# One step of a hybrid decoder on eight cores: the first tile's delta-rule recurrence laid beside the second tile's chain, its setup beside the first, and the chain's PSUM passes and signals rearranged

### What is the reference?

```python
def layer(x, ...):
    y, ... = mixer_block(rmsnorm(x, norm_mix_g), ...)   # w_in -> retention and delta rule -> w_a, w_b -> w_out
    x = x + y
    x = x + cross_attn(rmsnorm(x, norm_x_g), mk, mv, w_xq, w_xo)     # 256 memory tokens, 4 heads
    x = x + swiglu(rmsnorm(x, norm_ffn_g), w_gate, w_up, w_down)     # d_ff 2816
...
# gated delta rule, one chunk, per head
a   = jnp.where(strict, kk * gamma * beta, 0.0)
sol = lax.linalg.triangular_solve(a + eye, rhs, lower=True, unit_diagonal=True)
u, w = sol[..., :dv], sol[..., dv:]
v_new = u - w @ s
o = (qc * exp(g)) @ s + qk @ v_new
s = exp(g_last) * s + (kc * exp(g_last - g)).T @ v_new
```

### What does the change do?

- Rounds: the second tile's `setup` moves beside the first tile's `chain`, two rounds behind its start; the first tile's `rec` moves beside the second tile's `chain`, one round behind. The stage in which they ran together is gone. Only the second tile's `rec` stays alone.
- Buffers: the tiles PTg, KtG and VtG become one for each `tau`, and the waits for them look one block back instead of one tile. The room in SBUF comes from `dynamic_dma_scratch_size=8192`.
- Levels: in levels 1 and 2 VectorE goes through bank pair `a` and then `b`, while ScalarE goes through `b` and then `a`. In levels 0 and 3 each product takes one bank instead of two.
- Merging steps: the matmuls of the two products are issued one product after the other with a signal after each (`v_mm`, `v_mm2`), and the stage that follows waits for `v1` and `v2` separately.
- In block 0, VectorE's step on the samples' delta-rule state moves ahead of a `yield`.

The diff, with context cut, and without the renaming of tiles in `rec` and the table of semaphores:

```diff
...
@@ -192,6 +192,13 @@
+
+def behind(n, gen):
+
+    for _ in range(n):
+        yield
+    yield from gen
@@ -229,7 +236,7 @@
     for _ in range(2):
-        nc = bass.Bass("TRN2", target_bir_lowering=False)
+        nc = bass.Bass("TRN2", target_bir_lowering=False, dynamic_dma_scratch_size=8192)
         first = write_program(nc, first)
@@ -458,9 +465,10 @@
         V1s, V2s = N0, N0T
-        TTf = sbt("TTf", [128, 1024]); PTg = sbt("PTg", [128, 1024])
+        TTf = sbt("TTf", [128, 1024]); PTgT = [sbt(f"PTg{i}", [128, 1024]) for i in range(2)]
         QTdT = [sbt(f"QTd{i}", [128, 1024]) for i in range(2)]
-        KtG = sbt("KtG", [128, 1024]); VtG = sbt("VtG", [128, 1024])
+        KtGT = [sbt(f"KtG{i}", [128, 1024]) for i in range(2)]; VtGT = [sbt(f"VtG{i}", [128, 1024]) for i in range(2)]
+        PTg, KtG, VtG = PTgT[0], KtGT[0], VtGT[0]
         rtl = sbt("rtl", [128, 1024]); vnw = sbt("vnw", [128, 1024])
@@ -824,7 +832,6 @@
                                                  op0=ALU.mult, op1=ALU.add).then_inc(*K.to("s_sr", (b, h)))
-                yield
                 if b < NS:
@@ -1498,7 +1506,6 @@
             gsm, key = gsmT[tau], (blk, tau)
-            before = tau_before(blk, tau) if key != (0, 0) else None
             b = K.bank(("su", key))
@@ -1512,12 +1519,17 @@
             yield
-            if before:
-                E.wait_ge("sgm", (before, 1))
+            if blk:
+                E.wait_ge("sgm", ((blk - 1, tau), 1))
             E.e.activation(out=gsm[:, 40:48], in_=h3(GBm[:, :])[:, :, 127], func=AF.Copy).then_inc(*K.to("su_gl", key))
...
+
+        def lv_half(key, l, a):
+
+            b = K.bank(key) * 512
+            return h4(PS[:, b:b + 1024])[:, :, a, :] if l in (1, 2) else h3(PS[:, b:b + 512])
@@ -1543,17 +1555,18 @@
                 else:
-                    E.wait_ge("lv_cb", (key, l - 1))
+                    E.wait_ge("lv_ca", (key, l - 1))
                     if l > 1:
...
                 lo, hi = ((0, 128), (0, 256), (0, 256), (128, 256))[l]
-                ba = E.take(("la", key, l), 2, "lv_ca" if l < 3 else "lv_a", (key, l))
-                bb = E.take(("lb", key, l), 2, "lv_cb" if l < 3 else "lv_b", (key, l))
+                n = hi - lo
+                ba = E.take(("la", key, l), n // 128, "lv_ca" if l < 3 else "lv_a", (key, l))
+                bb = E.take(("lb", key, l), n // 128, "lv_b" if l else "lv_cb", (key, l))
                 for hh in range(4):
...
                     wb = WB[g][:, hh * 256: hh * 256 + 256]
-                    E.e.matmul(PS[:, ba * 512 + hh * 256 + lo: ba * 512 + hh * 256 + hi], lhsT=wb[:, 0:128], rhs=wa[:, lo:hi], start=True, stop=True)
-                    ins = E.e.matmul(PS[:, bb * 512 + hh * 256 + lo: bb * 512 + hh * 256 + hi], lhsT=wa[:, 0:128], rhs=wb[:, lo:hi], start=True, stop=True)
+                    E.e.matmul(PS[:, ba * 512 + hh * n: ba * 512 + (hh + 1) * n], lhsT=wb[:, 0:128], rhs=wa[:, lo:hi], start=True, stop=True)
+                    ins = E.e.matmul(PS[:, bb * 512 + hh * n: bb * 512 + (hh + 1) * n], lhsT=wa[:, 0:128], rhs=wb[:, lo:hi], start=True, stop=True)
                 ins.then_inc(*K.to("lv_mm", (key, l)))
@@ -1566,18 +1579,20 @@
                     ins = E.e.matmul(pb(b1, 128, hh * 128), lhsT=MO[g][l][:, hh * 128:(hh + 1) * 128], rhs=WA[g][:, hh * 256 + 128: hh * 256 + 256], start=True, stop=True)
-                    if not last:
+                ins.then_inc(*K.to("v_mm", (key, l)))
+                if not last:
+                    for hh in range(4):
                         ins = E.e.matmul(pb(b2, 128, hh * 128), lhsT=MOT[g][l][:, hh * 128:(hh + 1) * 128], rhs=WB[g][:, hh * 256 + 128: hh * 256 + 256], start=True, stop=True)
-                ins.then_inc(*K.to("v_mm", (key, l)))
+                    ins.then_inc(*K.to("v_mm2", (key, l)))
                 yield
                 E.wait_ge("v1", (key, l))
-                if not last:
-                    E.wait_ge("v2", (key, l))
                 b3 = E.take(("x1", key, l), 1, "ttf" if last else "x_a", key if last else (key, l))
...
                     ins = E.e.matmul(pb(b3, 128, hh * 128), lhsT=WB[g][:, hh * 256 + 128: hh * 256 + 256], rhs=V1s[g][:, hh * 128:(hh + 1) * 128], start=True, stop=True)
-                    if not last:
+                if not last:
+                    E.wait_ge("v2", (key, l))
+                    for hh in range(4):
                         ins = E.e.matmul(pb(b4, 128, hh * 128), lhsT=WA[g][:, hh * 256 + 128: hh * 256 + 256], rhs=V2s[g][:, hh * 128:(hh + 1) * 128], start=True, stop=True)
@@ -1591,10 +1606,12 @@
             if before:
-                E.wait_ge("mo", (before, 2)); E.wait_ge("rec_mm", before)
+                E.wait_ge("mo", (before, 2))
+            if blk:
+                E.wait_ge("rec_mm", ((blk - 1, tau), g))
             E.e.tensor_tensor(out=N0[g][:, :], in0=pb(K.bank(("kk", key))), in1=GBm[:, sl], op=ALU.mult).then_inc(*K.to("n0", key))
-            E.e.tensor_tensor(out=PTg[:, sl], in0=pb(K.bank(("qk", key))), in1=D1[:, sl], op=ALU.mult).then_inc(*K.to("ptg", key))
-            E.e.tensor_tensor(out=h3(KtG[:, sl]), in0=h3(pbb(K.bank(("kt", key)), 512)), in1=gsm[:, 32 + g * 4:36 + g * 4].unsqueeze(2).to_broadcast([128, 4, 128]),
+            E.e.tensor_tensor(out=PTgT[tau][:, sl], in0=pb(K.bank(("qk", key))), in1=D1[:, sl], op=ALU.mult).then_inc(*K.to("ptg", key))
+            E.e.tensor_tensor(out=h3(KtGT[tau][:, sl]), in0=h3(pbb(K.bank(("kt", key)), 512)), in1=gsm[:, 32 + g * 4:36 + g * 4].unsqueeze(2).to_broadcast([128, 4, 128]),
                               op=ALU.mult).then_inc(*K.to("ktg", key))
@@ -1616,11 +1633,12 @@
                     continue
-                pva = h4(PS[:, K.bank(("la", key, l)) * 512: K.bank(("la", key, l)) * 512 + 1024])
-                pvb = h4(PS[:, K.bank(("lb", key, l)) * 512: K.bank(("lb", key, l)) * 512 + 1024])
+                pva, pvb = lv_half(("la", key, l), l, 1), lv_half(("lb", key, l), l, 1)
                 E.wait_ge("lv_mm", (key, l))
-                E.e.tensor_tensor(out=wav[g][:, :, 1, :], in0=pva[:, :, 1, :], in1=wav[g][:, :, 1, :], op=ALU.add).then_inc(*K.to("lv_a", (key, l)))
-                E.e.tensor_tensor(out=wbv[g][:, :, 1, :], in0=pvb[:, :, 1, :], in1=wbv[g][:, :, 1, :], op=ALU.add).then_inc(*K.to("lv_b", (key, l)))
+                E.e.tensor_tensor(out=wav[g][:, :, 1, :], in0=pva, in1=wav[g][:, :, 1, :], op=ALU.add).then_inc(*K.to("lv_a", (key, l)))
+                if l < 3:
+                    E.wait_ge("lv_cb", (key, l))
+                E.e.tensor_tensor(out=wbv[g][:, :, 1, :], in0=pvb, in1=wbv[g][:, :, 1, :], op=ALU.add).then_inc(*K.to("lv_b", (key, l)))
             for l in range(3):
@@ -1638,9 +1656,9 @@
             E.wait_ge("ktg", key)
-            if before:
-                E.wait_ge("rtl", before)
-            E.e.activation(out=VtG[:, sl], in_=pbb(K.bank(("kt", key)), 512, 512), func=AF.Copy).then_inc(*K.to("vtg", key))
+            if blk:
+                E.wait_ge("rtl", ((blk - 1, tau), g))
+            E.e.activation(out=VtGT[tau][:, sl], in_=pbb(K.bank(("kt", key)), 512, 512), func=AF.Copy).then_inc(*K.to("vtg", key))
             yield
@@ -1650,22 +1668,20 @@
                     continue
-                pva = h4(PS[:, K.bank(("la", key, l)) * 512: K.bank(("la", key, l)) * 512 + 1024])
-                pvb = h4(PS[:, K.bank(("lb", key, l)) * 512: K.bank(("lb", key, l)) * 512 + 1024])
+                pva, pvb = lv_half(("la", key, l), l, 0), lv_half(("lb", key, l), l, 0)
                 E.wait_ge("lv_mm", (key, l))
+                if not l:
+                    E.wait_ge("wa", (key, 1)); E.wait_ge("wb", (key, 1))
+                E.e.activation(out=wbv[g][:, :, 0, :], in_=pvb, func=AF.Copy).then_inc(*K.to("lv_cb", (key, l)))
                 if l:
                     E.wait_ge("lv_a", (key, l))
-                else:
-                    E.wait_ge("wa", (key, 1)); E.wait_ge("wb", (key, 1))
-                E.e.activation(out=wav[g][:, :, 0, :], in_=pva[:, :, 0, :], func=AF.Copy).then_inc(*K.to("lv_ca", (key, l)))
-                if l:
-                    E.wait_ge("lv_b", (key, l))
-                E.e.activation(out=wbv[g][:, :, 0, :], in_=pvb[:, :, 0, :], func=AF.Copy).then_inc(*K.to("lv_cb", (key, l)))
+                E.e.activation(out=wav[g][:, :, 0, :], in_=pva, func=AF.Copy).then_inc(*K.to("lv_ca", (key, l)))
             for l in range(3):
...
                 if l < 2:
+                    E.wait_ge("v_mm2", (key, l))
                     E.e.activation(out=V2s[g][:, :], in_=pb(K.bank(("v2", key, l))), func=AF.Copy).then_inc(*K.to("v2", (key, l)))
...
@@ -1732,11 +1748,11 @@
-            r = ret(E, blk)
+            r, last = ret(E, blk), NT - 1
             merge_with(post, setup(E, blk, 0), *([snorm(E)] if blk == S_NORM else []))
-            for tau in range(NT):
-                merge_with(post, chain(E, blk, tau, 0), chain(E, blk, tau, 1), r, *([gn(E, blk)] if tau == NT - 1 else []))
```

(12 more changed lines are left out.)

### What did one profiled run look like?

How to read it: one execution, slowest core, us unless ns; L and a number is a source line. 1 busy time by engine, 2 the same in 40 slices (tenths; PEclk the granted TensorE clock), 3 DMA queues, 4 the chain that set the end, 5 groups by cost and what they waited for, 6 DMA issues and landing times.

```text
span 3209.4 us, 57839 instructions; the slowest of 8 cores (3187.3 to 3209.4 us)
## 1 busy us (share of the span) xinstructions
PE 2152.3 (67%) x19093; PEld 1746.4 (54%) x19093; DVE 1733.3 (54%) x3545; ACT 1413.5 (44%) x3207; POOL 191.8 (6%) x287
## 2 busy tenths in 40 slices
PE   1665454576755877776786678666866696769684
PEld 1444353455544656655575557555755585557573
DVE  1244343566525655666666656665666656665531
ACT  0242554435513355445534653464436443744220
POOL 2111001000011000000000000000010000100000
PEclk9787665678887989898988889888988897889797
DMA  8999799855297543666266626662667265725459
GB/s 124 196 208 177 117 176 198 140 171 171 84 195 179 192 152 106 207 220 208 93 214 218 210 80 205 218 218 79 214 196 239 73 221 184 256 73 190 148 172 85
DMA packets 313070, 546.15 MB, mean 170 GB/s; under 512 B 47872, under 2 KB 201040, under 8 KB 312768
## 3 DMA queue, kind: packets, MB, share of 16 engines
q1 hardware_dynamic: 188720, 416.26, 42.7%
q0 software_dynamic: 124064, 126.19, 21.3%
HBM read 532.87 MB, written 77.93 MB: 190 GB/s over the span
## 4 chain that ended last, share of the span: by engine, by line
PE 38%; DVE 21%; DMA 13%; issue 11%; ACT 11%; SPq 5%; DVEq 1%; ACTq 0%; POOL 0%; POOLq 0%
PE PS L404 20%; PE PS L413 5%; PE PS L2021 3%; DMA wslot<-w_in 3%; DVE tmpA_p L1294 3%; DMA wslot<-scr 2%; DMA scr<-wslot 2%; DMA wslot<-w_up 1%; DVE hnT_p L388 1%; SPq L765 1%; DMA XF_p<-sgdn 1%; DMA wslot<-w_down 1%; ACT xn_p L364 1%; PE PS L809 1%; PE PS L1555 1%
## 5 line engine op out<-in xcount | busy, mean ns | idle before, releaser
L404 PE MATMUL PS<-hnT_p,wslot 128*128 128x256 bf16 x7424 | 961.2, 290 | 122.5 <-DVE hnT_p L388 48.6
L404 PEld LDWEIGHTS PS<-hnT_p,wslot 128*128 128x128 bf16 x7424 | 750.8, 104 | 270.7 <-issue 142.4
L1294 DVE SCALAR_TENSOR_TENSOR tmpA_p<-CIN_p,cw,tmpA_p 128x256 f32<-128x256 f32 x576 | 279.0, 484 | 61.7 <-DVE tmpA_p L1294 1.4
L2021 PE MATMUL PS<-wslot,FA_p 128*128 128x256 bf16 x1408 | 171.3, 280 | 56.6 <-DMA wslot<-scr 26.7
L2021 PEld LDWEIGHTS PS<-wslot,FA_p 128*128 128x128 bf16 x1408 | 139.6, 101 | 80.0 <-issue 60.7
L2130 DVE TENSOR_TENSOR FA_p<-tmpA_p,PS 128x256 bf16<-128x256 f32 x176 | 73.0, 418 | 194.3 <-PE PS L404 129.6
L1555 PE MATMUL PS<-WA_p,WB_p 128*128 128x128 bf16 (+1 forms) x512 | 103.9, 261 | 76.8 <-ACT WA_p L1660 34.5
L396 PE MATMUL PS<-ident_b,xn_p 128*128 128x128 bf16 x400 | 40.4, 281 | 150.2 <-DVE xn_p L379 150.1
L413 PE MATMUL PS<-wslot,FA_p 128*128 128x256 bf16 x1024 | 130.8, 281 | 12.5 <-DVE FA_p L1905 11.2
L2106 DVE TENSOR_TENSOR XF_p<-XF_p,PS 128x256 f32<-128x256 f32 x128 | 53.5, 418 | 157.0 <-PE PS L2021 131.0
L1291 DVE TENSOR_SCALAR tmpA_p<-CIN_p,cw 128x256 f32<-128x256 f32 x192 | 67.0, 349 | 127.5 <-ACT CIN_p L1241 124.2
(11 more groups left out here) (448 smaller groups left out, 4648.1 us busy)
## 6 DMA issues: line engine op xcount, KB each, us to landing
wslot<-scr SPq DMA_DIRECT2D x638, 512.0 KB, 4.6
scr<-wslot SPq DMA_DIRECT2D x58, 512.0 KB, 7.8
wslot<-w_in POOLq DMA_DIRECT2D x36, 512.0 KB, 21.5
XF_p<-cmk POOLq DMA_DIRECT2D x16, 1024.0 KB, 6.5
wslot<-scr SPq DMA_DIRECT2D x28, 384.0 KB, 6.2
ORX_p<-xp POOLq DMA_DIRECT2D x8, 1024.0 KB, 6.7
XF_p<-xp POOLq DMA_DIRECT2D x8, 1024.0 KB, 7.0
yp<-XF_p POOLq DMA_DIRECT2D x8, 1024.0 KB, 8.9
```

What stands on the lines that cost most here:

```text
L404: ins = E.e.matmul(pb(b, ntok), lhsT=wv(t, k, ncols, j * 128, 128), rhs=src[:, k * ntok:(k + 1) * ntok], start=(k == 0), stop=(k == nk - 1))
L1294: E.e.scalar_tensor_tensor(out=CACC[r][:], in0=CIN[cc % 8][:, i:i + TB], scalar=cw[:, i * 24 + cc:i * 24 + cc + 1], in1=CACC[r][:], op0=AL ...
L2021: ins = E.e.matmul(pb(b, WC)[0:P.tw, :], lhsT=P.FA[:, kk * P.tb + tau * P.tw: kk * P.tb + (tau + 1) * P.tw], rhs=wv(tiles[g][1], k, WC, 0, ...
```

### How fast was the old version?

| | us |
|---|---|
| median of 3 runs | 3237.46 (3223.68 to 3374.85) |
| profiled execution, its own time | 3210.97 |
| its span, slowest core (4) | 3209.4 |
| spans of the 8 cores | 3187.3 to 3209.4 |
| granted TensorE clock, 8 cores | 0.834 to 0.840 |
| busy: PE / VectorE / ScalarE / GpSimd | 2152.3 / 1733.3 / 1413.5 / 191.8 |
| chain that ended last: PE / VectorE / DMA / issue / ScalarE | 38% / 21% / 13% / 11% / 11% |

### What happened to the run time?

The edit cost 1.4% of the run time.

The kernel became slower: 3281.7 us (median of 4 runs, 3268.8 to 3398.76) against 3232.59 us, ratio 1.0142 with a 95% interval of 1.0092 to 1.0193. The profiled execution took 3292.06 us, its span on the slowest core (core 1) 3290.5 us. A few executions of every kernel are disturbed and several per cent longer; the ratios leave them out and the medians do not, so kernels are compared here by ratios.

What follows compares the result with a forecast made beforehand. It took the order in which TensorE gets its work as the bound: 8.2 + 5 - 1.2 = 12 us a block, in 7 blocks 84 us, so 3237 - 84 = 3153 us, between 3090 and 3215.

Steps and rivals of the forecast that it cites:

- what is gained is idle time at the end: Middle block, end of second chain: portions last into the final recurrence, gaining the 8.2 us idle of an 18 us window.
- The stage that was taken away: First recurrence and second setup, between the chains: TensorE busy 27.67 of 29.00 us; work goes into chains, 14 portions move behind.
- the way to the other side: Both chains: program order makes them wait for recurrence steps, some 9 us a block, about 3300 us; chance of slower 0.06.
- beside the first chain, 1 to 2 us back: First chain: the second setup's VectorE and ScalarE work enters where VectorE is already busy, costing 1 to 2 us a block.
- 5 us a block: Levels and merging steps of the chains: cutting TensorE's waits of 4.8 and 9.4 us was counted as 5 us gained.
- The 9.4 us wait at the head of the merging steps: TensorE's waits a block that signals by halves can cut: 9.4 us, part of the basis for the 5 us gain.
- The matmuls stay: Whole middle block: the change leaves the matmuls as they are; only idle time at the end is gained.
- Block 0 has other filler and I count nothing: Block 0: no gain counted because its filler differs; the forecast gain comes from 7 other blocks.

### Why was the prediction wrong?

It forecast 3153 us, 84 us less; measured were 3281.7 us, 49 us more. **The main cause is the new order of the rounds**: with it (and its buffers) alone the kernel took 1.95% more than before, and with everything but it changed it took as long as before (ratio 1.001). In a middle block the stretch between the two chains, where the stage was taken away, became 30.0 us shorter (45.8 to 15.8 us), but the first chain became 6.6 us longer, the second 15.5 us and the last recurrence 21.5 us. The whole block took 13.3 us more (327.6 to 340.9 us). Of these, 6.7 us are the place of the filler, the dense work of the block before that is dealt out in portions (with eight portions put back ahead of the second chain the block took 334.2 instead of 340.9 us). Another 6.3 us are the first recurrence beside the second chain (with it in a stage of its own, at the same place of the filler, 327.9 us). Block lengths came in steps of 3.4 us in all kernels, so each of the two shares is two steps and is not known more finely.

- *The step that failed: "what is gained is idle time at the end", 8.2 us a block.* The prediction rightly counted that the filler would now last into the final recurrence, and then took TensorE's idle time there as room for it. But every engine works its program in order, and the recurrence is a chain of dependent steps. The portions did not fall into its gaps; they stood in front of its steps. The last recurrence went from 6.6 to 28.1 us, and from the first chain to the norm (core 3, the sixth block) TensorE's idle time rose by 7.7 us instead of falling. The portions that landed there were also bad ones to have there: the down product, for whose weights TensorE sat idle 4.5 us, and the final norm, with 5 us of TensorE waiting for the VectorE pass behind it. With five portions moved ahead the last recurrence took 12.3 us, with eight 8.4 us.
- *The stage that was taken away had nothing to give.* The prediction noted that TensorE was busy 27.67 of its 29 us. The recurrence's VectorE steps ran there beside dense matmuls and cost little: without them, the filler unchanged, such a stage was only 2.2 us shorter. Beside the second chain they stand in VectorE's queue ahead of passes that the chain waits for. This was the way to the other side that the prediction named, at 9 us a block; it was there, at 3.2 us with 14 portions of filler ahead of the second chain and at 6.3 us with eight.
- *The second setup "beside the first chain, 1 to 2 us back"* was too small: the first chain grew from 45.4 to 52.0 us. What it gave back could not be told apart. With the first recurrence in a stage of its own the first chain took 51.8 us and the block no more than before (327.9 us), but six filler portions had moved too. The setup's place alone, with the filler held, was not tried.
- *The level passes and the signals by halves, "5 us a block",* gave nothing with the old rounds (327.8 against 327.6 us) and 3.7 us, one step, with the new (340.9 against 344.6 us). The two passes in place of three were there: in one level of the second chain ScalarE and VectorE began together at 2278.06 and 2278.07 us, and their second passes at 2278.85 and 2278.76 us. But TensorE gained nothing by it. With the old rounds it waited 6.1 us for ScalarE's passes in the first chain, before the change 5.9 us, and the first chain went from 45.4 to 45.9 us. The 9.4 us wait at the head of the merging steps was misread as one that signals by halves can cut. It is a wait for VectorE's passes behind the second matmul stage; the diff splits the signal of the first stage alone, while the second still signals once behind both products and the next step waits for both passes. With the old rounds it measured 10.4 us. In the changed kernel's second chain, which had 630 instead of 476 matmuls, TensorE had no such wait, and the block was longer all the same.
- *"The matmuls stay"* held for their number only. In one block, from the first chain to the norm, they kept TensorE busy 129.2 us instead of 123.5 us. Of these 5.7 us, 5.2 are in the first chain, which has 374 instead of 370 matmuls and had a granted clock of 0.87 instead of 0.96. In the other kernels its busy time went with the clock too: 31.55 us at 1.00 with the old rounds and the rest changed, 41.12 us at 0.81 with the new rounds alone.
- *"Block 0 has other filler and I count nothing"* missed the one large gain. It fell from 431.8 to 407.8 us. There the filler waits for transfers, and what the prediction hoped for in the other blocks took place. These are the stretch up to the second chain and the second chain, before and then after (core 3; length, busy time of PE, PEld, DVE, ACT and POOL, granted clock, DMA share, GB/s):

```profile
489.40:569.80 80.40, 32.94 (x230) 25.30 (x229) 29.32 (x73) 34.40 (x91) 7.73 (x10) 0.58 1.08 198
569.80:636.10 66.30, 36.42 (x293) 28.41 (x291) 41.64 (x85) 29.67 (x65) 5.59 (x7) 0.65 0.79 148
```

```profile
497.20:516.80 19.60, 6.72 (x44) 5.19 (x43) 5.08 (x15) 6.29 (x17) 1.70 (x2) 0.56 1.09 183
516.80:616.50 99.70, 56.43 (x471) 45.81 (x469) 60.51 (x139) 53.04 (x128) 10.90 (x13) 0.67 1.11 197
```

The two together went from 146.7 to 119.3 us, and the rate of the transfers in the second chain from 148 to 197 GB/s. The transfers no longer slackened in the second chain. That the filler's place is the cause fits the series with more of it ahead (block 0 at 407.8, 417.7 and 433.7 us for none, five and eight portions); that it works through the transfers is not shown, since no run changed them.

### What carries over to other kernels?

Idle time of an engine in a chain of dependent steps is no room for filler if the filler is interleaved in program order: count how long each portion stands ahead of the chain's next step, and on which engine, its own waits for transfers included. Before taking away a stage, look at what bounds it: a stage that dense work fills anyway hides other engines' work nearly for free (here 2.2 us for 5.9 us of VectorE work), and the same work moved beside a chain of dependent steps is paid for. And look at which portions land at the new end, since the last ones of a filler (here a product that waits for its weights, then a norm across three engines) are not the average ones.

### What did the runs show of the hardware?

A few microseconds of waiting show in the matmuls behind them. In the last recurrence TensorE had just worked through the end of the down product at a granted clock of 1.00 (2345.20 to 2350.70 us), and the 128-column matmuls behind it, still at 1.00, started 0.05 to 0.06 us apart. After 5.00 us of waiting, at 0.50, the same matmuls started 0.10 to 0.11 us apart (start, us of the instruction, what):

```profile
2352.21 0.22 PE L1712 MATMUL PS<-QTd_p,SGb_p 128*128 128x128 bf16 x1 [1.15 <-DVE vnw_p L1727]
2352.26 0.22 PE L1713 MATMUL PS<-PTg_p,vnw_p 128*128 128x128 bf16 x1
2352.32 0.22 PE L1714 MATMUL PS<-vnw_p,KtG_p 128*128 128x128 bf16 x1
...
2358.04 0.27 PE L1712 MATMUL PS<-QTd_p,SGb_p 128*128 128x128 bf16 x1 [5.00 <-DVE vnw_p L1727]
2358.10 0.31 PE L1713 MATMUL PS<-PTg_p,vnw_p 128*128 128x128 bf16 x1
2358.20 0.31 PE L1714 MATMUL PS<-vnw_p,KtG_p 128*128 128x128 bf16 x1
2358.31 0.31 PE L1712 MATMUL PS<-QTd_p,SGb_p 128*128 128x128 bf16 x1
```

These are the two levels of 2.4 and 1.2 GHz. The Trainium skill (TensorE: Matmul & The Clock Gate, Wait — 56ns, not 53.3ns?) gives 55.6 and 106.7 ns from start to start for 128 columns at these two levels, and the trace agrees.

The lengths of blocks come in steps. Counted from the first matmul of a block's first chain to that of the next block's, 229 of the 256 blocks 3 to 6 (eight kernels, eight cores) lie within 0.5 us of 327.7, 331.1, 334.5, 337.9, 341.3, 344.7 or 348.2 us, which are 3.4 us apart. On one and the same kernel some blocks are a step longer or shorter than the rest: before the change 30 of 32 took 327.0 to 328.0 us and the other two 330.8 and 331.1 us. So a saving in one stage can show as nothing in the block, or as a whole step, and the differences of 3 to 7 us that the experiments rest on are one or two steps each. Why the lengths fall so, no run here shows.

The cores of the changed kernel were also farther apart in the profiled execution: the spans ran from 3221.5 to 3290.5 us, before from 3187.3 to 3209.4 us. The slowest had a granted clock of 0.827 and the others 0.835 to 0.842. This pair overstates the difference: in other executions the cores lay up to 60 us apart before the change too, and 61 and 71 us after it. Why was not looked into; the stages of the middle blocks are nearly alike on all cores.
